# One projection tile moved from the prompt's attention to the samples' attention

### What does this kernel compute?

```python
p = rmsnorm(x, norm_mix_g) @ w_in
a_q, a_k, a_v, i_q, i_k, i_w, p_b, c_q, gates = split_last(p, IN_SIZES)
...
o_a = dsa_fn(a_q, a_k, a_v, i_q, i_k, i_w)      # top-k softmax attention; samples: 1024 cached + 32 new keys
o_b, wkv_new, shift_new = rwkv7_time_mix(p_b, shift_prev, wkv_prev, *rwkv_params)
o_c = cross_attend(c_q.reshape(B, T, N_HEADS_C, HEAD_DIM_C), mem_k, mem_v)
...
merged = (g[:, :, 0] * (o_a @ w_branch_a) + g[:, :, 1] * (o_b @ w_branch_b)
          + g[:, :, 2] * (o_c @ w_branch_c))
return x + merged @ w_out, a_k, a_v, i_k, wkv_new, shift_new
```

### What does the change do?

The second tile of the recurrent projection (`pb` 13, 16 steps) is no longer made by the end of the prompt's attention. Slots ("p", 30) to ("p", 33) keep one step each instead of three, 34 and 35 none, and the prompt's end needs only `pb` 12. Four new slots in the samples' attention hold 6, 3, 3 and 4 steps: after the scores, after each group's transposes, and after the second value product. The tile's halves go to banks 3 and 4. Bank 4 is free since group 0 works in banks 5 to 7: the value product and the transpose back use the rest of the group's third bank. The cross attention waits for both halves to be emptied.

```diff
@@ -244,14 +244,21 @@
     return sum(halves(m) for m in range(FILL0, n)) + h
 
 
+def half_bank(f):
+
+    f0 = half_at(job_at("pb", 13))
+    return 3 + f - f0 if f in (f0, f0 + 1) else 2 + f % 2
+
+
 def fill_plan():
 
 
     steps = [(n, h, k) for n in range(FILL0, BRANCH0) for h in range(halves(n)) for k in range(KT)]
     waits = [(("pre", 0), 24)]
-    waits += [(("p", u), 5 if u < 13 else 3) for u in range(36)]
-    waits += [(("need", "cq", 3), 0), (("need", "pb", 13), 0), (("close", "p", 0), 0)]
-    waits += [(("x", v), 4) for v in range(11)] + [(("need", "pb", 8), 0)]
+    waits += [(("p", u), 5 if u < 13 else 3 if u < 30 else int(u < 34)) for u in range(36)]
+    waits += [(("need", "pb", 12), 0), (("close", "p", 0), 0)]
+    waits += [(("s", n), b) for n, b in enumerate((6, 3, 3, 4))]
+    waits += [(("need", "pb", 13), 0)] + [(("x", v), 4) for v in range(11)] + [(("need", "pb", 8), 0)]
     waits += [(("c", n), b) for n, b in enumerate((10, 6, 3, 3))]
     for j in range(4):
         if j == 0:
@@ -299,7 +306,7 @@
 
 
 
-KV_SLAB = slabs_before(("p",), ("need", "cq", 3), ("need", "pb", 13), ("close", "p", 0)) + RING
+KV_SLAB = slabs_before(("p",), ("need", "pb", 12), ("close", "p", 0), ("s",)) + RING
 MKS_SLAB = max(KV_SLAB, slabs_before(("x",), ("need", "pb", 8)))
 MVS_SLAB = max(MKS_SLAB, slabs_before(("c", 0), ("c", 1)))
 
@@ -437,7 +444,7 @@
         za = R[:, NB + 1680:NB + 1936]
         ot = cut(R, B + 3584, 2, P)
         pr = [R[:, B + 4256:B + 5312], R[:, B + 1152:B + 1152 + KEYS]]
-        s_bank = (4, 0)
+        s_bank = (5, 0)
         pt = cut(R, B, 9, P)
 
         pp = [R[:, B + 512 * n:B + 512 * (n + 1)] for n in (0, 1, 2, 7)]
@@ -957,7 +964,7 @@
 
                 kind, idx, sl, c0_, w, _ = JOBS[n]
                 f = half_at(n, h)
-                a, z, b, cols = k == 0, k == KT - 1, 2 + f % 2, slice(h * HALF, (h + 1) * HALF)
+                a, z, b, cols = k == 0, k == KT - 1, half_bank(f), slice(h * HALF, (h + 1) * HALF)
                 if a:
                     if f < 2:
                         out_of(FILL0 - 1, pe)
@@ -1161,8 +1168,7 @@
                 if v >= 2:
                     p_out(v - 2)
                 fill("p", 2 * v + 1)
-            fill("need", "cq", 3)
-            fill("need", "pb", 13)
+            fill("need", "pb", 12)
             fill_close("p", 0)
 
 
@@ -1189,6 +1195,7 @@
                     mm = pe.matmul(ps[:, sb_ + h, 0:w], repb[0:NS, P * hb:P * (hb + 1)], biass[0:NS, 512 * h:512 * h + w],
                                    start=False, stop=True)
                 mm.then_inc(s["s_score"], 1)
+            fill("s", 0)
             for hb in range(2):
                 sb_ = s_bank[hb]
                 pe.wait_ge(s["s_prob"], hb + 1)
@@ -1196,23 +1203,27 @@
                     w = P if t < 8 else NS
                     mm = pe.transpose(ps[0:w, sb_ + t // 4, P * (t % 4):P * (t % 4 + 1)], pr[hb][:, P * t:P * t + w], ident)
                 mm.then_inc(s["s_pT"], 1)
+                fill("s", 1 + hb)
                 pe.wait_ge(s["s_pT_out"], 3 * (hb + 1))
                 for t in range(9):
                     for b4 in range(4):
                         row = slice(32 * b4, 32 * b4 + 32)
                         if t < 8:
-                            pe.matmul(ps[row, sb_ + 3, 0:P], pt[:, t, row], kvb[4 * hb + b4][:, t, P:2 * P],
+                            pe.matmul(ps[row, sb_ + 2, P:2 * P], pt[:, t, row], kvb[4 * hb + b4][:, t, P:2 * P],
                                       start=(t == 0), stop=False)
                         else:
-                            pe.matmul(ps[row, sb_ + 3, 0:P], pt[0:NS, 8, row], vt[0:NS, 4], start=False,
+                            pe.matmul(ps[row, sb_ + 2, P:2 * P], pt[0:NS, 8, row], vt[0:NS, 4], start=False,
                                       stop=True).then_inc(s["vs_used"], 1)
+            fill("s", 3)
+            fill("need", "pb", 13)
             for hb in range(2):
                 pe.wait_ge(s["o_tok"], hb + 1)
-                pe.transpose(ps[:, s_bank[hb] + 3, P:2 * P], ot[:, hb], ident).then_inc(s["o_feat"], 1)
+                pe.transpose(ps[:, s_bank[hb] + 2, 2 * P:3 * P], ot[:, hb], ident).then_inc(s["o_feat"], 1)
 
 
             pe.wait_ge(s["s_exp"], 2)
             pe.wait_ge(s["oA_out"], 8)
+            pe.wait_ge(s["half_out"], half_at(job_at("pb", 13)) + 2)
             def x_score(v):
                 t, h0 = v // 2, 2 * (v % 2)
                 if v >= 3:
@@ -1634,7 +1645,7 @@
                     act.wait_ge(s["gemm_done"], n + 1)
                 else:
                     act.wait_ge(s["half_done"], n - job_at("cq") + 1)
-                b, cols = 2 + half_at(n, h) % 2, slice(h * HALF, (h + 1) * HALF)
+                b, cols = half_bank(half_at(n, h)), slice(h * HALF, (h + 1) * HALF)
                 src, fn = ps[:, b, 0:HALF], ACT.Copy
                 if kind == "mk":
                     last = act.activation(mkT[:, idx], ps[:, b, 0:NMEM], fn)
@@ -1728,8 +1739,7 @@
                         act.activation(pp[u % 4][:, 0:n], pp[u % 4][:, 0:n], ACT.Copy,
                                        scale=ri[:, u % 4:u % 4 + 1]).then_inc(s["p_prob"], 1)
                 evacs("p", 2 * v + 1)
-            evacs("need", "cq", 3)
-            evacs("need", "pb", 13)
+            evacs("need", "pb", 12)
             evacs("close", "p", 0)
 
             for hb in range(2):
@@ -1737,21 +1747,25 @@
                 flat = ps[:, s_bank[hb]:s_bank[hb] + 3].rearrange("p a b -> p (a b)")[:, 0:KEYS]
                 act.activation(pr[hb], flat, ACT.Exp, bias=nm[:, hb:hb + 1], scale=0.125,
                                accum_out=sm[:, hb:hb + 1]).then_inc(s["s_exp"], 1)
+            evacs("s", 0)
             for hb in range(2):
                 sb_ = s_bank[hb]
                 act.wait_ge(s["s_pT"], hb + 1)
                 act.activation(pt[:, 0:4], cut(ps[:, sb_], 0, 4, P), ACT.Copy).then_inc(s["s_pT_out"], 1)
                 act.activation(pt[:, 4:8], cut(ps[:, sb_ + 1], 0, 4, P), ACT.Copy).then_inc(s["s_pT_out"], 1)
                 act.activation(pt[0:NS, 8], ps[0:NS, sb_ + 2, 0:P], ACT.Copy).then_inc(s["s_pT_out"], 1)
+                evacs("s", 1 + hb)
                 act.wait_ge(s["vs_used"], 4 * (hb + 1))
-                act.activation(ot[:, hb], ps[:, sb_ + 3, 0:P], ACT.Copy).then_inc(s["o_tok"], 1)
+                act.activation(ot[:, hb], ps[:, sb_ + 2, P:2 * P], ACT.Copy).then_inc(s["o_tok"], 1)
             for hb in range(2):
                 act.wait_ge(s["o_feat"], hb + 1)
                 for g in range(2):
                     gp = slice(64 * g, 64 * g + 64)
                     dst = aq3[gp, :, SEQ + 16 * hb:SEQ + 16 * hb + 16].rearrange("p t (b q) -> p b t q", b=4)
-                    src = ps[gp, s_bank[hb] + 3, P:2 * P].rearrange("p (b g t q) -> p b g t q", b=4, g=2, t=4)[:, :, g]
+                    src = ps[gp, s_bank[hb] + 2, 2 * P:3 * P].rearrange("p (b g t q) -> p b g t q", b=4, g=2, t=4)[:, :, g]
                     act.activation(dst, src, ACT.Copy).then_inc(s["oA_out"], 1)
+            evacs("s", 3)
+            evacs("need", "pb", 13)
 
             for v in range(NX + 3):
                 if v < NX:
```

### What did one profiled run look like?

How to read it: one execution, slowest core, us unless ns; L and a number is a source line. 1 busy time by engine, 2 the same in 40 slices (tenths; PEclk the granted TensorE clock), 3 DMA queues, 4 the chain that set the end, 5 groups by cost and what they waited for, 6 DMA issues and landing times.

```text
span 1271.7 us, 25154 instructions
## 1 busy us (share of the span) xinstructions
PE 1208.5 (95%) x10591; PEld 1078.6 (85%) x10594; DVE 706.7 (56%) x1126; ACT 407.8 (32%) x792; POOL 87.8 (7%) x148
## 2 busy tenths in 40 slices
PE   7999999899999999999999999999999999999994
PEld 5658777577777788888798889999999999999994
DVE  6889999432442743753663386655444345344445
ACT  2110355343224333442452342242332132133120
POOL 1100000011130520020010020000000000000000
PEclk9999999999999999999999999999999999999997
DMA  9121644244100220230141145621223212212201
GB/s 339 43 106 66 206 123 150 88 165 152 61 11 26 89 98 19 75 122 19 62 148 61 46 139 175 252 100 67 95 72 102 98 67 100 100 67 100 100 34 71
DMA packets 39506, 127.64 MB, mean 100 GB/s; under 512 B 5234, under 2 KB 17522, under 8 KB 30178
## 3 DMA queue, kind: packets, MB, share of 16 engines
q1 hardware_dynamic: 36674, 120.95, 27.1%
q0 software_dynamic: 1440, 4.56, 1.1%
q10 hardware_dynamic: 1280, 0.53, 0.2%
HBM read 111.88 MB, written 14.13 MB: 99 GB/s over the span
## 4 chain that ended last, share of the span: by engine, by line
PE 82%; DVE 13%; ACT 2%; issue 1%; DMA 1%; DVEq 0%; SPq 0%; ACTq 0%
PE ps L949 13%; PE ps L948 13%; PE ps L952 13%; PE ps L976 6%; PE ps L929 5%; PE ps L985 5%; PE ps L1340 4%; DVE R L2055 4%; PE ps L987 4%; PE ps L986 4%; DVE small L2054 3%; PE ps L1291 2%; DVE small L2120 1%; PE ps L971 1%; DVE R L2271 1%
## 5 line engine op out<-in xcount | busy, mean ns | idle before, releaser
L560 ACT ACTIVATE wh<-land 128x1024 fp32r<-128x1024 f32 (+1 forms) x120 | 116.2, 970 | 184.7 <-PE ps L952 184.7
L570 DVE TENSOR_TENSOR wl<-land,wh 128x1024 fp32r<-128x1024 f32 (+1 forms) x120 | 135.2, 1127 | 26.7 <-ACT wh L560 25.9
L976 PE MATMUL ps<-xn,ring 128*128 128x272 f32 x576 | 148.4, 400 | 0.0
L948 PE MATMUL ps<-xhi,wh 128*128 128x272 f32 x512 | 138.3, 288 | 2.3 <-DVE wl L570 1.2
L949 PE MATMUL ps<-hl,wh 128*128 128x272 f32 x512 | 138.2, 289 | 0.0
L949 PE MATMUL ps<-xlo,wh 128*128 128x272 f32 x512 | 138.1, 289 | 0.0
L948 PE MATMUL ps<-hh,wh 128*128 128x272 f32 x512 | 138.1, 288 | 0.0
L976 PEld LDWEIGHTS ps<-xn,ring 128*128 128x128 f32 x576 | 104.1, 190 | 24.3 <-issue 6.2
L985 PE MATMUL ps<-xhi,wh 128*128 128x272 f32 x384 | 121.3, 316 | 1.3 <-ACT pb L1652 1.3
L987 PE MATMUL ps<-xhi,wl 128*128 128x272 f32 x384 | 110.8, 288 | 0.0
L986 PE MATMUL ps<-xlo,wh 128*128 128x272 f32 x384 | 110.6, 288 | 0.0
(11 more groups left out here) (417 smaller groups left out, 2341.8 us busy)
## 6 DMA issues: line engine op xcount, KB each, us to landing
land<-in_slabs SPq DMA_DIRECT2D x48, 1024.0 KB, 4.8
ring<-in_slabs SPq DMA_DIRECT2D x17, 1024.0 KB, 6.8
gates<-R SPq DMA_DIRECT2D x24, 272.0 KB, 2.4
merge<-gates SPq DMA_DIRECT2D x24, 272.0 KB, 4.2
land<-in_slabs SPq DMA_DIRECT2D x12, 512.0 KB, 3.9
xT<-in_mks SPq DMA_DIRECT2D x8, 512.0 KB, 5.5
R<-in_kv SPq DMA_DIRECT2D x24, 128.0 KB, 2.0
pb<-in_kv SPq DMA_DIRECT2D x24, 128.0 KB, 2.0
```

Source lines behind the costliest of these rows:

```text
L560: act.activation(hi, src, ACT.Copy).then_inc(s["weights_hi"], 1)
L570: eng.tensor_tensor(lo, src, hi.bitcast(F32), ALU.subtract).then_inc(s["weights_lo"], 1)
L948: pe.matmul(ps[:, b + h, 0:HALF], whi[:, k], hi[k][:, c], start=a, stop=False)
L976: mm = pe.matmul(ps[:, b, 0:HALF], W[:, k, c0_:c0_ + w], xn3[:, k, cols], start=a, stop=z)
```

### How fast was the old version?

| | |
|---|---|
| median of 3 runs | 1271.76 us (1271.44 to 1275.68) |
| the profiled execution: time, span | 1273.48 us, 1271.7 us |
| TensorE (PE) busy | 1208.5 us, 95% |
| VectorE (DVE) busy | 706.7 us, 56% |
| ScalarE (ACT) busy | 407.8 us, 32% |
| chain that ended last, by engine | PE 82%, DVE 13%, ACT 2% |
| mean granted TensorE clock | 0.99 |

### Faster or slower?

Change in run time: -0.35%.

Over 20 runs each the changed kernel took 0.9965 of the time of the kernel before (95% interval 0.9949 to 0.9982): about 4.5 us less, between 2.3 and 6.5. Medians in those runs were 1270.65 us after and 1273.91 us before. Three of the 20 runs before took 1287 to 1288 us, so the medians, 3.3 us apart, are nearer to what the traces show than the ratio is. The profiled execution after took 1269.61 us with a span of 1267.8 us, against 1271.7 us.

A forecast was written before the change was run, and what follows sets the result against it. TensorE, in program order, was taken to set the end from the prompt's last softmax tiles to the cross attention. Terms -5.3 + 2.8 - 1.8 = -4.3 us gave 1267.5 us, range 1265.0 to 1270.7.

The forecast's parts named there:

- the prompt's end: Prompt's last slots: 16 fill steps fewer start the samples' scores 5.3 us earlier; four from slots 30 and 31 save nothing.
- the clock in the samples: Samples' attention: with the waits filled, both value products run at granted clock 1.00, saving 1.8 us.
- The last output copy: End of the prompt's attention: its last output copy on ScalarE now shows, by about 0.2 us over the wait it replaces.
- The samples' waits: Samples' attention: the moved steps go mostly into waits of 2.4 us and 1.3 us each, adding 2.8 us together.
- The strongest way to be slower: Samples' attention: clock falls early, moved steps run at 0.50, samples grow about 10 us, time about 1276 us; slower: chance 0.04.

### Why was the prediction right on the time, and wrong at the prompt's end?

The main cause: 16 fill steps left the prompt's end, where TensorE set the time, for waits in the samples' attention, where they cost 2.6 us and the full clock that came with them gave 2.5 us back. The samples' scores start 3.37 us earlier, and the stretch from there to the cross attention is only 0.13 us longer (21.05 against 20.92 us). With the same steps in one block behind the waits, that stretch took 29.11 us and the kernel 1.0043 of the time before.

- **The time.** Predicted 1267.5 us from 1271.76 us, so 4.3 us less; measured ratio 0.9965, about 4.5 us less (2.3 to 6.5). That these two agree so closely is in part luck: the cross attention starts 3.24 us earlier, where 4.25 us were predicted, and the medians of 20 runs differ by 3.3 us. The median after, 1270.65 us, is just inside the range; it lies some 3 us above the forecast also because the kernel before measured 1273.91 us in these runs. Two terms were off, in opposite directions: the prompt's end by 1.9 us, the clock in the samples by 0.7 us.
- **The prompt's end: this step failed.** I said that the four steps ahead of the prompt's wait for ScalarE (slots 30 and 31) save nothing when they are taken away, gave their absence no cost, and put the samples' scores 5.3 us earlier. They came 3.37 us earlier, 0.3 us of that only because VectorE's chain, and with it the end of the wait, came earlier in this execution (230.12 instead of 230.42 us). I had taken the prompt's matmuls at full clock, since they were so before. Thinned out on both sides of the wait for ScalarE, TensorE was granted 0.50, the 1.2 GHz level, from 231.5 to 234.4 us, and a product of 16 matmuls took 1.98 instead of 1.09 us. The transposes ahead of this product, the product and the fill step behind it took 3.77 us in the chain, against 2.12 us for the same pieces at full clock: 1.65 us. With the 0.4 us of the next point that is 2.1 of the 2.2 us that are missing behind the wait (3.07 us won from its end to the scores, of 5.3). So the steps were not free: the clock fell in all four traces whose prompt's end is short of fill steps on at least one side of the wait, and in none of the four where it is not. With spare steps (matmuls whose sums nobody reads) put back ahead of the wait alone it fell (7.56 us from wait to scores, 7.44 without them); with spare steps behind the wait alone it had fallen before they began (8.07 us); with both it held (6.42 us). Each of these three is one trace, and what exactly TensorE has to do there to keep its clock stays open.
- **The last output copy.** It cost 0.6 us and not 0.2: from the last product's end at 236.37 us it took 1.19 us until the scores, in place of a wait of 0.55 us before, so 0.64 us more. ScalarE's copy ended at 237.00 us; the trace shows nothing that TensorE waited for in the remaining 0.56 us, and this stays open.
- **The samples' waits** held. Taking the moved steps in was predicted to cost 2.8 us at an unchanged clock. Measured from the samples' scores to the cross attention: 21.05 us in the changed kernel against 18.43 us with the tile left in the prompt and spare steps that just fit the waits, so 2.6 us.
- **The clock in the samples** held, with the size too small: predicted 1.8 us, measured 2.5 us (from the samples' scores to the cross attention 20.93 us with only the new bank order, 18.43 us with spare steps in the waits on top of it). I counted only the value product, 4.2 to 2.3 us. The transposes ahead of it were slow too, 1.55 against 1.14 us.
- **The strongest way to be slower**, a clock that falls early enough for the moved steps themselves, did not happen in the samples: 12 matmul records took 3.02 us there, as they did in the prompt before. The clock did fall, but in the prompt.

The Trainium skill, in "TensorE: Matmul & The Clock Gate", section "A second HAM failure mode: psum-queue depth-cycling", tells of a kernel in which TensorE idles briefly but frequently between groups of matmuls, so that its clock swings between its two rates and throughput is lost in going down and up again between the bursts. The trace agrees in so far as short waits were enough: with spare steps ahead of the prompt's wait, waits of 1.6 and 0.3 us, 1.1 us apart, were followed by a granted clock of 0.55 over 3.2 us. In that stretch the clock fell and came back once; it did not swing.

### What carries over to other kernels?

Work on the engine that sets the time can be worth moving into that engine's own waits: here the same tile was a gain in three waits and a loss as one block behind them. Steps that fill slack ahead of a wait look free in the sum of waits, but they may be what holds TensorE's clock; before they are thinned out, ask what is left for TensorE to do on both sides of the wait. After such a change, read the granted clock window by window, since its mean over the run only went from 0.990 to 0.992 while the half clock moved from one stage to another.

### What was not expected of the hardware?

- The granted clock fell when TensorE had already gone back to work, and how long after differed. Before the change the samples' wait ended at 248.34 us and the clock was 0.50 from about 249.2 us; after it, the prompt's wait ended at 230.12 us and the clock was 0.50 from 231.5 us. With two spare steps in a later slot, so with the same program up to there, it was 0.57 already over the first 1.05 us behind that wait. What comes behind the wait pays the price.
- The same wait did not always lower the clock as far: behind 3.96 us of waiting near the kernel's end, the same four matmuls took 2.15 us in six traces, 1.60 us in one and 1.15 us in one. One trace of a kernel is one case of its clock.
- Nine steps whose results are thrown away made the stretch from the samples' scores to the cross attention 2.5 us shorter (18.43 against 20.93 us).
